# The opening of a hybrid retention and attention layer: column-grouped modulation matvecs and another order of the first products

### What is the reference?

```python
def adaln_params(cvec, w_ada, b_ada):
    mod = jax.nn.silu(cvec) @ w_ada + b_ada
    return split_cols(mod, (D_MODEL, D_MODEL, D_MODEL))
...
    shift, scale, gate = adaln_params(c, w_ada, b_ada)
    shift_c, scale_c, gate_c = adaln_params(c_ctx, w_ada, b_ada)
    hx = rms_norm(x, norm_w) * (1 + scale[:, None]) + shift[:, None]
    hc = rms_norm(ctx, norm_w) * (1 + scale_c) + shift_c
    px = hx @ w_in
    ret_k, ret_v, att_k, att_v, ret_q, ret_g, att_q, att_g, mg_ret, mg_att = split_cols(px, IN_SPLITS)
```

### Which lines change?

The four modulation blocks come in another order (scale and shift of the first half, then of the second). Each of a block's eight partial matvecs goes to one of four groups of 32 columns, with 32-wide stationary operands that hold the two vectors and zeros; bias enters as a ninth matmul. The four partial sums are evicted as a high and a low part of 128 partitions and are summed and spread in one step of two fp32r passes. The norm weight is spread by itself and multiplied in later. The key and value weights come ahead of the query weights, own tile and tile 1 get their keys and values before the query projection, and tile 2 in pieces around the query products. The ring gains an early slot in memory that is used later for other things; queues of all engines are reordered to match. Waits for rows taken from PSUM are split by kind.

```diff
-    order = []
+    order = [("kv", 0, kh) for kh in range(2)]
     for ch in range(2):
         order += [("rq", ch, kh) for kh in range(2)]
-    order += [("kv", 0, kh) for kh in range(2)]
     order += [("wk", h, 0) for h in range(RH)]
...
-SLOTS = 7
+N_KV, N_RQ, N_WK, N_AQ, N_AG, N_GATED, N_RG, N_WV = (AT[(name, 0, 0)] for name in ("kv", "rq", "wk", "aq", "ag", "ma", "rg", "wv"))
+SLOTS = 8
+EARLY_SLOT = 7
 def slot_plan():
-    ring, plan = [0, 1, 2, 3], []
+    ring, plan = [1, 2, 3], []
     for n, (name, _, _) in enumerate(STREAM):
         if name == "kv":
-            plan.append(4 if n == N_KV else ring.pop(0))
+            plan.append(0 if n == N_KV else 4)
+            continue
+        if n == N_RQ + 3:
+            plan.append(EARLY_SLOT)
...
+ADA_SPLIT = 4
+ADA_W = P // ADA_SPLIT
+ADA_ORDER = (2, 0, 3, 1)
...
             load_ada(0)
-            load_ada(1)
             load_x(0)
-            load_ada(2)
-            load_ada(3)
-            load_w(0)
-            load_w(1)
-            for n in range(3):
-                sp.wait_ge(ada_used, n + 1)
-                load_w(2 + n)
+            for n in range(1, 4):
+                load_ada(n)
+            load_w(N_KV)
             load_x(1)
+            load_w(N_KV + 1)
             load_rope(1)
             load_rope(2)
-            load_w(N_KV + 1)
+            for n in range(4):
+                sp.wait_ge(ada_used, n + 1)
+                load_w(N_RQ + n)
             spill_h(0)
-            load_w(N_WK)
-            load_w(N_WK + 1)
+            load_x(2)
             spill_h(1)
-            load_w(N_WK + 2)
-            load_x(2)
+            for n in range(N_WK, N_WK + 3):
+                load_w(n)
             load_x(3)
-            for n in range(N_WK + 3, N_AQ + 3):
+            spill_kv(0)
+            spill_kv(1)
+            load_rope(3)
+            spill_h(2)
+            load_x(4)
+            load_w(N_WK + 3)
+            spill_h(3)
+            for n in range(N_AQ, N_AQ + 3):
                 load_w(n)
-            for t in range(T):
-                if t and t + 3 < T:
+            for t in range(2, T):
...
+            act.copy(vec_wide[:, :, 0:2], vec_cols[:].rearrange("p (v k) -> p k v", k=KT)).then_inc(wide_ready, 1)
+            act.wait_ge(rows_in, 48)
+            act.copy(pick_r[:].rearrange("p v i -> p (v i)"), pick[:, 0:2 * P]).then_inc(pick_ready, 1)
...
+            def high_sums(n):
+                act.wait_ge(ada_used, n + 1)
+                act.copy(rows_hi[:, n * W:(n + 1) * W], ps[:, 6 + n % 2, :]).then_inc(sums_hi, 1)
...
             squares(0)
-            for t in range(1, XT - 1):
-                mask_slot(mask_of(t), t - 1)
-            hi_w(0)
             root(0)
-            hi_w(1)
+            for half in range(2):
+                act.wait_ge(norm_done, half + 1)
+                act.copy(norm_bc[:, half * W:(half + 1) * W], ps[:, half, :]).then_inc(norm_out, 1)
+            high_sums(0)
+            act.copy(rel[:], dist[:, 4, :]).then_inc(rel_ready, 1)
+            masks_own()
             def high_own(half):
                 act.wait_ge(own_turned if half == 0 else h_turned, 1)
                 act.copy(flat(own[0][:, 4 * half:4 * half + 4, :]), ps[:, half, :]).then_inc(own_hi if half == 0 else ht_hi, 1)
+            high_sums(1)
             high_own(0)
-            for m in range(2):
-                rows_from_psum(m)
+            shift_row(1)
+            masks_context()
+            high_sums(2)
+            for t in range(1, 4):
+                mask_slot(mask_of(t), t - 1)
+            high_sums(3)
             high_own(1)
-            for m in range(2, 4):
-                rows_from_psum(m)
-            hi_w(2)
-            hi_w(3)
-            rows_from_psum(4)
-            rows_from_psum(5)
+            shift_row(3)
             hi_w(N_KV)
             squares(1)
             root(1)
-            mask_slot(mask_of(XT - 1), XT - 2)
-            rows_from_psum(6)
-            rows_from_psum(7)
+            hi_w(N_KV + 1)
+            shift_row(4)
+            shift_row(5)
+            high_h(1)
+            hi_w(N_RQ)
+            kv_tile(0)
+            for n in range(1, 4):
+                hi_w(N_RQ + n)
+            kv_tile(1)
...
+            def low_sums(n):
                 at = slice(n * W, (n + 1) * W)
-                if n < 2:
-                    ins = dve.tensor_tensor(ada_rows[:, at], ps[0:2, n % 2, :], b_rows[:, at], ALU.add)
-                else:
-                    step.then(dve.tensor_tensor(ada_rows[:, at], ps[0:2, n % 2, :], b_rows[:, at], ALU.add))
-                    ins = dve.scalar_tensor_tensor(out=ada_rows[:, at], in0=ada_rows[:, at], scalar=1.0,
-                                                   in1=norm_rows[:, (n - 2) * W:(n - 1) * W], op0=ALU.add, op1=ALU.mult)
-                ins.then_inc(rows_sum, 1)
+                dve.wait_ge(sums_hi, n + 1)
+                dve.tensor_tensor(rows_lo[:, at], ps[:, 6 + n % 2, :], rows_hi[:, at].bitcast(F32), ALU.subtract).then_inc(sums_lo, 1)
...
+            def scale_row(m):
+                row, half = BC_ROWS[m]
+                at = slice(half * W, (half + 1) * W)
+                dve.wait_ge(bc_done, m + 1)
+                dve.wait_ge(norm_out, half + 1)
+                dve.scalar_tensor_tensor(out=mod_rows[:, row, at], in0=ps[:, BC_BANKS[m], :], scalar=1.0, in1=norm_bc[:, at],
+                                         op0=ALU.add, op1=ALU.mult).then_inc(scale_out, 1)
+            def own_half(half):
+                v = xh[0][:, half * W:(half + 1) * W]
+                scaled, ready = ((own_scaled, own_ready), (x_scaled, h0_ready))[half]
+                dve.wait_ge(bc_done, 2 * half + 1)
+                dve.scalar_tensor_tensor(out=v, in0=ps[:, BC_BANKS[2 * half], :], scalar=1.0, in1=v,
+                                         op0=ALU.add, op1=ALU.mult).then_inc(scaled, 1)
+                dve.wait_ge(bc_done, 2 * half + 2)
+                dve.wait_ge(scaled, 1)
+                dve.tensor_tensor(v, v, ps[:, BC_BANKS[2 * half + 1], :], ALU.add).then_inc(ready, 1)
+            def low_own(half):
...
-            add_row(0)
-            add_row(1)
+            mean_square(0)
+            dve.wait_ge(x_rms, 1)
+            step.then(dve.reciprocal(stat_x[:, 2, 0:1], stat_x[:, 1, 0:1]))
+            dve.wait_ge(norm_out, 2)
+            step.then(dve.scalar_tensor_tensor(out=xh[0][:], in0=xh[0][:], scalar=stat_x[:, 2, 0:1], in1=norm_bc[:],
+                                               op0=ALU.mult, op1=ALU.mult))
+            low_sums(0)
+            low_sums(1)
+            own_half(0)
+            scale_row(0)
+            low_own(0)
             dve.wait_ge(mask_exp, 6)
             m0 = p_raw[:, 0, :]
             dve.tensor_tensor(heads(m0), heads(m0), by_heads(2), ALU.mult)
@@ -1057,42 +1138,24 @@
             for i, t in enumerate((0, XT, XT + 1)):
                 v = p_raw[:, t, :]
                 dve.tensor_tensor(v, v, mask_b[:, i, :], ALU.add).then_inc(mask_done, 1)
-            mean_square(0)
-            add_row(2)
-            add_row(3)
-            dve.wait_ge(x_rms, 1)
-            step.then(dve.reciprocal(stat_x[:, 2, 0:1], stat_x[:, 1, 0:1]))
-            for half in range(2):
-                v = xh[0][:, half * W:(half + 1) * W]
-                scaled, ready = ((own_scaled, own_ready), (x_scaled, h0_ready))[half]
-                dve.wait_ge(bc_done, 2 * half + 1)
-                dve.scalar_tensor_tensor(out=v, in0=v, scalar=stat_x[:, 2, 0:1], in1=ps[:, BC_BANKS[2 * half], :],
-                                         op0=ALU.mult, op1=ALU.mult).then_inc(scaled, 1)
-                dve.wait_ge(bc_done, 2 * half + 2)
-                dve.wait_ge(scaled, 1)
-                dve.tensor_tensor(v, v, ps[:, BC_BANKS[2 * half + 1], :], ALU.add).then_inc(ready, 1)
-            def low_own(half):
-                dve.wait_ge(own_hi if half == 0 else ht_hi, 1)
-                hi, lo = (flat(v[:, 4 * half:4 * half + 4, :]) for v in own)
-                dve.tensor_tensor(lo, ps[:, half, :], hi.bitcast(F32), ALU.subtract).then_inc(own_lo if half == 0 else ht_lo, 1)
-            low_own(0)
+            low_sums(2)
+            low_sums(3)
+            own_half(1)
+            scale_row(2)
+            lo_w(N_KV)
             low_own(1)
-            lo_w(2)
-            lo_w(3)
             mean_square(1)
-            lo_w(N_KV)
             scale(1)
             lo_w(N_KV + 1)
-            for ch in range(2):
+            scale_row(6)
+            scale_row(7)
+            low_h(1)
+            lo_w(N_RQ)
...
+            norm_k(0)
+            lo_w(N_RQ + 2)
+            lo_w(N_RQ + 3)
+            norm_k(1)
+            mean_square(2)
+            scale(2)
+            lo_w(N_WK)
+            low_rq(0)
+            low_h(2)
+            low_rq(1)
+            lo_w(N_WK + 1)
+            lo_w(N_WK + 2)
             for h in range(RH):
                 low_qp(h)
                 if h == 0:
```

(186 more changed lines are left out.)

154 lines of the change are left out of this document (85 added, 69 removed).

### What did one profiled run look like?

How to read it: one execution, slowest core, us unless ns; L and a number is a source line. 1 busy time by engine, 2 the same in 40 slices (tenths; PEclk the granted TensorE clock), 3 DMA queues, 4 the chain that set the end, 5 groups by cost and what they waited for, 6 DMA issues and landing times.

```text
span 495.8 us, 5106 instructions; the slowest of 8 cores (483.4 to 495.8 us)
## 1 busy us (share of the span) xinstructions
PE 445.7 (90%) x1972; PEld 341.8 (69%) x1972; DVE 258.0 (52%) x267; ACT 278.2 (56%) x380; POOL 205.0 (41%) x110
## 2 busy tenths in 40 slices
PE   3986997989999999999598978999999999997866
PEld 0111675777888888887386867878788887785645
DVE  0336556343346332248765466558674254577982
ACT  2894875743424242346777766649836554576630
POOL 0006010133745473003708445609967683304723
PEclk9997598899999999999888989999999999999979
DMA  7899199532532311589943435556565456999901
GB/s 228 294 327 343 59 268 304 191 149 86 178 115 95 130 63 65 171 276 256 322 171 120 170 104 201 205 138 246 176 198 195 156 248 254 290 319 330 375 0 44
DMA packets 22644, 97.39 MB, mean 196 GB/s; under 512 B 2646, under 2 KB 6616, under 8 KB 13658
## 3 DMA queue, kind: packets, MB, share of 16 engines
q1 hardware_dynamic: 21600, 96.42, 57.8%
q10 hardware_dynamic: 1020, 0.64, 0.5%
HBM read 88.67 MB, written 8.39 MB: 196 GB/s over the span
## 4 chain that ended last, share of the span: by engine, by line
PE 57%; DMA 18%; DVE 8%; ACT 6%; issue 5%; POOL 5%; SPq 1%; ACTq 0%; POOLq 0%
PE ps L1342 40%; DMA w_raw<-stream_dram 12%; PE ps L1610 9%; DMA ada<-ada_dram 5%; DVE w_lo L983 5%; PE ps L1354 4%; PE ps L1385 3%; ACT w_hi L631 3%; POOL w_lo L556 2%; PE ps L1376 2%; DMA hn_raw<-h_rows 1%; POOL hn_lo L618 1%; DVE ada_rows L1040 1%; POOL xh L562 1%; DVE sT_lo L1198 1%
## 5 line engine op out<-in xcount | busy, mean ns | idle before, releaser
L556 POOL TENSOR_TENSOR w_lo<-w_raw,w_hi 128x2048 fp32r<-128x2048 f32 x22 | 107.5, 4887 | 129.4 <-ACT w_hi L631 129.4
L631 ACT CAST w_hi<-w_raw 128x2048 fp32r<-128x2048 f32 x62 | 118.1, 1911 | 44.1 <-DMA w_raw<-stream_dram 44.1
L983 DVE TENSOR_TENSOR w_lo<-w_raw,w_hi 128x2048 fp32r<-128x2048 f32 x40 | 115.0, 2886 | 31.9 <-ACT w_hi L631 31.8
L1342 PE MATMUL ps<-w_hi,own_hi 128*128 128x512 f32 x120 | 50.5, 421 | 2.8 <-DVE w_lo L983 2.5
L1342 PE MATMUL ps<-w_lo,own_hi 128*128 128x512 f32 x120 | 48.5, 405 | 0.0
L1342 PE MATMUL ps<-w_hi,own_lo 128*128 128x512 f32 x120 | 48.3, 402 | 0.0
L618 POOL TENSOR_TENSOR hn_lo<-hn_raw,hn_hi 128x512 fp32r<-128x512 f32 x20 | 34.7, 1760 | 24.0 <-ACT hn_hi L912 24.0
L562 POOL TENSOR_TENSOR xh<-xh,mod_rows 128x1024 f32<-128x1024 f32 x9 | 21.5, 2391 | 48.2 <-DVE xh L1023 33.4
L1385 PE MATMUL ps<-ada,vec_cols 128*2 128x512 f32 x64 | 29.7, 625 | 10.9 <-DMA ada<-ada_dram 10.9
L1342 PEld LDWEIGHTS ps<-w_hi,own_hi 128*128 128x128 f32 x120 | 23.8, 199 | 11.2 <-DVE w_lo L983 3.6
L1610 PE MATMUL ps<-p_hi,hn_hi 128*128 128x512 f32 x80 | 31.1, 389 | 0.0
(11 more groups left out here) (217 smaller groups left out, 953.2 us busy)
## 6 DMA issues: line engine op xcount, KB each, us to landing
w_raw<-stream_dram SPq DMA_DIRECT2D x62, 1024.0 KB, 7.0
ada<-ada_dram SPq DMA_DIRECT2D x8, 1024.0 KB, 20.4
xh<-tokens_dram SPq DMA_DIRECT2D x10, 512.0 KB, 4.2
h_rows<-xh SPq DMA_DIRECT2D x10, 512.0 KB, 2.7
hn_raw<-h_rows SPq DMA_DIRECT2D x20, 256.0 KB, 3.3
kv_rows<-kvst SPq DMA_DIRECT2D x10, 256.0 KB, 2.2
k_raw<-kv_rows SPq DMA_DIRECT2D x1, 1280.0 KB, 8.2
v_raw<-kv_rows SPq DMA_DIRECT2D x1, 1280.0 KB, 11.5
```

The source lines that it names most:

```text
L556: pool.tensor_tensor(w[SLOT[n]][1][:], w_raw(n), w[SLOT[n]][0][:].bitcast(F32), ALU.subtract).then_inc(w_lo_pool, 1)
L631: act.copy(w[SLOT[n]][0][:], w_raw(n)).then_inc(w_hi, 1)
L983: dve.tensor_tensor(w[SLOT[n]][1][:], w_raw(n), w[SLOT[n]][0][:].bitcast(F32), ALU.subtract).then_inc(w_lo_dve, 1)
L1342: ins = pe.matmul(out, stat[a], mov[b], start=start and k == 0 and i == 0, stop=stop and k == len(terms) - 1 and i == 2)
```

### How fast was the old version?

| what | value |
|---|---|
| timed runs | 514.44 us median (497.74 to 517.8) |
| the profiled execution | 497.63 us, span 495.8 us on the slowest core, 483.4 us on the fastest |
| TensorE busy | 445.7 us, 90% of the span |
| ScalarE, VectorE, GpSimd busy | 278.2, 258.0, 205.0 us |
| mean granted clock of the slowest core | 0.955 |
| TensorE's longest waits in all | 10.9 us for modulation weights, 6.8 us for sT_lo |

### What happened to the run time?

Run time went up by 8.0%.

The changed kernel takes 538.74 us (535.58 to 540.66, six runs), the kernel before 498.42 us beside it. The ratio is 1.080 (95% interval 1.075 to 1.086): slower by 40 us, where 13 us less were forecast. One thing is needed to read these numbers: the kernel's time is that of its slowest core, and in the profiled run all eight cores ran a long stretch at a granted clock of 0.81, while the spans and mean clocks of the other five runs show the same on one to three pairs of cores.

The account below looks back on a forecast made before the run. The prediction took TensorE to set the end, so time saved in the opening, where other things hold it, should reach the end. 497.6 us less 13 us for the earlier first product gave about 485 us, range 479 to 500.

Parts of the forecast that it names:

- the matvecs end at 34 us: Opening: matvecs made four column groups wide were to end at about 34 us, not 40.6.
- The last weights: Opening: last modulation weights, with one token tile, were estimated to arrive at about 33 us, at 337 GB/s.
- two ordinary evictions: Opening, after matvecs: the 5.7 us repair of a two-partition row on VectorE was to become two evictions.
- a spread of two passes: Opening: each fp32 row spread of about 1.9 us at half clock was to become two fp32r passes of about 0.4 us.
- the first key and value product at 43 us: End of the opening: first projection product expected at about 43 us, 13 us earlier than before.
- Tile 2 among the query products: Query products before the loop: tile 2 was to fill the wait there, worth another 1 to 3 us.
- the clock of the loop: Loop of tiles: the prediction named no change of granted clock there and gave it no term.
- the strongest counter-argument: Opening: column groups do not overlap, longer ScalarE and VectorE queues delay products; about 500 us, no separate chance given.

### Why was the prediction wrong?

**Measured.** 538.7 us instead of the 485 us forecast; the range ended at 500 us. The 40 us above the kernel before have two parts, which one profiled run of the changed kernel holds side by side. Its four cores at full clock left the loop of tiles at a median of 235.5 us, its four cores at a granted clock of 0.81 at 249.8 us; in the kernel before the median of the eight cores is 210.9 us. So the new opening costs about 25 us and the lower clock about 14 us; by the slowest core of each kind (214.0, 236.5 and 254.4 us), 23 and 18 us. The main cause is the opening: TensorE now stands still more and longer on its way into the loop, 50.6 us of waits up to the third tile's scores against 21.2 us before. What brought the lower clock was not found.

**Step that failed first: the matvecs end at 34 us.** They ended at 53.0 us. The forecast was right about the matvecs themselves: a block took 3.2 to 3.9 us, mostly at a granted clock of 0.50, instead of 6.95 us. It was too low in three other places.

- The last weights were put at about 33 us. They landed at 41.2 us on the slowest core and at 35.0 to 38.5 us on the others.
- The chain between the blocks was counted as "two ordinary evictions". Those evictions stand in the queues of ScalarE and VectorE behind other work. The first block's sums, complete at 14.9 us, were cast at 26.6 us, since ScalarE waited for the distances until 19.5 us and then computed decay constants and the norm. The third block's, complete at 41.0 us, were cast at 42.7 us behind mask exponentials and split at 46.0 us behind 3.3 us of mask sums. The fourth block's matvecs, behind the third's spread in TensorE's queue, ran from 49.7 us. In the kernel before, this work was done while TensorE was busy with its long matvecs, and no spread stood between the blocks; the shorter matvecs of the new order no longer cover it.
- Each block's bias matmul took 1.0 to 1.9 us and was counted as nothing; a spread of two passes took 1.2 us from its start to its end (28.9 to 30.1 us) instead of about 0.8 us. With its breaks, TensorE ran at a granted clock of 0.50 from 24 to 41 us, where the kernel before was at 1.00.

With the sums put ahead of the constants and masks, and the last weights there at 37.3 us, the matvecs still ended at 42.7 us.

**Step that failed second: the first key and value product at 43 us, kept to the end.** It started at 62.3 us. The 9 us from the last matvec to it were forecast rightly (9.3 us, of which 5.3 us are a wait for the low part of the first weights); the late start is that of the matvecs. And an earlier start was not the whole cure. With the sums drawn ahead of constants and masks it started at 51.6 us, 10.7 us earlier, and the cores left the loop at 229.0 to 231.6 us, some 5 us before those of the changed kernel at full clock. The kernel took 517.9 us, no more than 1 us under the 518.7 us of a variant that starts near 62 us and has the next tile's turn drawn ahead. The masks then stood ahead of the copies of the queries and held up the products there (4.8 us for one copy). With the masks left out as well, and the pauses among the query products filled, the kernel took 506.4 us. So some 12 us of the 20 us went with these changes together; about 8 us stay with other waits, chiefly for low parts of weights, and which of them binds was not settled.

**Tile 2 among the query products was to gain 1 to 3 us.** It rather opened two pauses. The turn of tile 2 waited 6.7 us for GpSimd, which had two rotations of keys (from 81.7 to 95.0 us) ahead of the shift. The last key weights, loaded only when the first head's slot came free at 106.8 us, held up the fourth query product by 6.2 us, because too little work was left between the first and the fourth product. Spreading tile 2 over the four products brought that wait down to 4.1 us only and gained nothing that can be told from the spread of the cores, as the products then waited for split queries.

**Step that was missing: the clock of the loop.** The forecast took it as 1.00, as before. In the changed kernel it was 0.81 in the loop of both profiled runs, and the spans and mean clocks show at least one such pair of cores in all twelve runs. Of the thirteen runs of the kernel before beside it two took 514 and 518 us, the other eleven 494 to 501 us. So in these two series the level came with the change. Why is open. A long pause ahead of the loop was tried as the cause. With nothing but a pause of 5.2 us put into the kernel before, it took 519.2 us instead of 498.3 us on one chip (ratio 1.046, 1.037 to 1.055): the granted clock fell to 0.50, returned to 1.00 and then went to 0.81 on two pairs of cores, while the other two pairs, with the same pause, stayed at 1.00. On another chip the same pause gave 504.4 us with the loop at full clock, and one run of five with a pair at the lower level. Over both chips five runs of nine with the pause show the level, and eight of fourteen of the kernel before without it. So a pause is not shown to bring it. What the traces do show is its place: with the first of the changed kernel's pauses closed, the level began behind the next one, 50 us later, and the kernel took 529.9 us; on another chip the same kernel had its whole loop at 1.00 and took 518.7 us.

**What the strongest counter-argument had right.** It named long queues on ScalarE and VectorE that hold up each next product, and gave 500 us. The mechanism is the measured one, its size is 518 us at full clock; that the groups might not overlap was wrong.

### What carries over to other kernels?

When a long operation is shortened, list what the other engines did under its cover and where it stands in their in-order queues: its dependents will now wait there. Saved time at the start is only worth what the next wait leaves of it, so follow every hand-over to the first stretch in which the bounding engine never waits, and compare the times at which that stretch begins, over all cores. And look at the granted clock in that stretch for every core: here it made 14 to 18 us of the difference, and a forecast that carries it over from the kernel before does not see this.

### What did the runs show of the hardware?

The granted clock had a third level beside 0.50 and 1.00. In the loop of tiles it was 0.81 for some 150 us (between 107 and 269 us in the first profiled run after, with about 10 us at 0.50 in between). In all five profiled runs that show it in the loop, it began 2 to 9 us after the clock had come back from 0.50 to 1.00, with TensorE then busy almost without a break. One more run shows it elsewhere: with the third tile's turn drawn ahead, on cores 0 and 1 from about 475 us, after some 165 us at 1.00 without a dip.

The Trainium skill, page "TensorE: Matmul & The Clock Gate", section "Seeing it yourself", describes a peak-current limiter that takes a die to 13/16 of the clock when three of its cores run dense matmuls. The level agrees with this trace (13/16 is 0.8125, the windows show 0.81). Two things differ here, and the measurement decides: cores 0, 1, 4 and 5 were at 0.81 while 2, 3, 6 and 7 were at 1.00, with a 5.2 us pause put into the kernel before, so it goes by pairs of cores and not by the die; and in the profiled run of the kernel before all eight cores were busy at least 79.4 us of the 80 us from 120 to 200 us, at 1.00.

Column groups of 32 overlap also in fp32: eight matvecs of 512 columns in 3.2 to 3.9 us, though the granted clock there was mostly 0.50, against 6.95 us at 1.00 for eight in a row.
